# Weight granules in an fp32 encoder trunk: products with the low part of the weights moved to the end of each granule

### What does this kernel compute?

```python
for i in range(DEPTH):                       # DEPTH = 2, D_MODEL = 1024, SEQ = 256
    h = _rmsnorm(x, norm_g[i, 0]) * (1 + sc1) + sh1
    if kind == 0:
        y = _retention_mixer(h, ret_w_in[j], ret_decay_logit[j], ret_w_out[j])   # 1024 -> 6144, 2048 -> 1024
    elif kind == 1:
        y = _gmlp_mixer(h, gm_w_in[j], gm_ln_g[j], gm_ln_b[j], gm_w_s[j], gm_b_s[j], gm_w_out[j])
...
    x = x + g1 * y
    h = _rmsnorm(x, norm_g[i, 1]) * (1 + sc2) + sh2
    x = x + g2 * _grouped_moe(h, router_w, router_b, moe_w_gate_up[i], moe_w_down[i])
return _rmsnorm(x, final_g)

# in _grouped_moe, for each of 16 experts:
    gu = t @ w_gate_up[e]
    hid = jax.nn.silu(gu[:, :D_EXPERT]) * gu[:, D_EXPERT:]
    y = y + gates[:, e:e + 1] * (hid @ w_down[e])
```

### Which lines change?

In each granule the products with `w_high` come first and those with `w_low` last. TensorE waits for `high_ready` ahead of the first and for `low_ready` ahead of the second. Two places keep a single wait for `low_ready` at the start: the granule that ends a dense stage tile by tile (`last_one`), and the last granule of the last expert group. `dense_rows_first` and `dense_cols_first` are not touched, nor is any other engine. `w_used` still comes at the end of the granule.

```diff
@@ -406,15 +406,33 @@
 
 
 
+                def products(kc, t, a, w):
+
+                    for h in range(2):
+                        last = pe.matmul(ps[:, bank + apart * t + h, :], a, w[:, m % SPLIT, kc, h * 512:(h + 1) * 512],
+                                         start=not started[t, h], stop=False, skip_group_check=True)
+                        started[t, h] = True
+                    return last
+
+                if last_one:
+                    pe.wait_ge(low_ready, m + 1)
+                    for t in range(TT):
+                        for kc in range(2):
+                            products(kc, t, act_high(kc, t), w_high)
+                            products(kc, t, act_high(kc, t), w_low)
+                            ins = products(kc, t, act_low(kc, t), w_high)
+                        if t == 0:
+                            ins.then_inc(tile_done, 1)
+                    return ins
+                pe.wait_ge(high_ready, m + 1)
+                for kc in range(2):
+                    for t in range(TT):
+                        products(kc, t, act_high(kc, t), w_high)
+                        products(kc, t, act_low(kc, t), w_high)
                 pe.wait_ge(low_ready, m + 1)
-                for kc, t in ([(0, 0), (1, 0), (0, 1), (1, 1)] if last_one else [(0, 0), (0, 1), (1, 0), (1, 1)]):
-                    for a, w in ((act_high(kc, t), w_high), (act_high(kc, t), w_low), (act_low(kc, t), w_high)):
-                        for h in range(2):
-                            ins = pe.matmul(ps[:, bank + apart * t + h, :], a, w[:, m % SPLIT, kc, h * 512:(h + 1) * 512],
-                                            start=not started[t, h], stop=False, skip_group_check=True)
-                            started[t, h] = True
-                    if last_one and (kc, t) == (1, 0):
-                        ins.then_inc(tile_done, 1)
+                for kc in range(2):
+                    for t in range(TT):
+                        ins = products(kc, t, act_high(kc, t), w_low)
                 return ins
 
             def dense_rows_first(m, stage):
@@ -469,15 +487,15 @@
 
             def dense_cols(m, bank, first, k0):
 
-                pe.wait_ge(low_ready, m + 1)
-                for kc in range(2):
-                    for cc in range(8):
-                        for i, (w, a) in enumerate(((w_high, h_high), (w_high, h_low), (w_low, h_high))):
-
-                            ins = pe.matmul(ps[:, bank + cc // 2, (cc % 2) * SEQ:(cc % 2 + 1) * SEQ],
-                                            w[:, m % SPLIT, kc, cc * P:(cc + 1) * P], a[:, k0 + kc, :],
-                                            start=(first and kc == 0 and i == 0 and cc % 2 == 0), stop=False,
-                                            skip_group_check=True)
+                for w, parts in ((w_high, (h_high, h_low)), (w_low, (h_high,))):
+                    pe.wait_ge(high_ready if w is w_high else low_ready, m + 1)
+                    for kc in range(2):
+                        for cc in range(8):
+                            for a in parts:
+                                ins = pe.matmul(ps[:, bank + cc // 2, (cc % 2) * SEQ:(cc % 2 + 1) * SEQ],
+                                                w[:, m % SPLIT, kc, cc * P:(cc + 1) * P], a[:, k0 + kc, :],
+                                                start=(first and kc == 0 and w is w_high and a is h_high and cc % 2 == 0),
+                                                stop=False, skip_group_check=True)
                 return ins
 
             def rows_of_h(m):
@@ -646,14 +664,16 @@
                     def up(e, j, s):
 
                         m = m0 + s
-                        pe.wait_ge(low_ready, g * MOE_GRAN + (m + 1))
-                        for kc in range(2):
-                            k = 2 * j + kc
-                            for i, (a, w) in enumerate(((h_high, w_high), (h_high, w_low), (h_low, w_high))):
-                                for h in range(2):
-                                    last = pe.matmul(ps[:, 2 * (e % 2) + h, :], a[:, k, (g % 2) * P:(g % 2 + 1) * P],
-                                                     w[:, m % SPLIT, kc, h * 512:(h + 1) * 512],
-                                                     start=(k == 0 and i == 0), stop=(k == KC - 1 and i == 2))
+                        for w, parts in ((w_high, (h_high, h_low)), (w_low, (h_high,))):
+                            pe.wait_ge(high_ready if w is w_high else low_ready, g * MOE_GRAN + (m + 1))
+                            for kc in range(2):
+                                k = 2 * j + kc
+                                for a in parts:
+                                    for h in range(2):
+                                        last = pe.matmul(ps[:, 2 * (e % 2) + h, :], a[:, k, (g % 2) * P:(g % 2 + 1) * P],
+                                                         w[:, m % SPLIT, kc, h * 512:(h + 1) * 512],
+                                                         start=(k == 0 and w is w_high and a is h_high),
+                                                         stop=(k == KC - 1 and w is w_low))
                         last.then_inc(w_used, 1)
 
                     def turn_hid(e):
@@ -668,18 +688,31 @@
                         m = m0 + s
                         if j == 0:
                             pe.wait_ge(hid_low, g * PER_GROUP + (N_EXPERTS * layer + e + 1))
-                        pe.wait_ge(low_ready, g * MOE_GRAN + (m + 1))
-                        by_half = last_group and s == MOE_GRAN - 1
-                        for halves in ((0,), (1,)) if by_half else ((0, 1),):
+
+                        def products(w, parts, halves):
+
                             for kc in range(2):
                                 f = 2 * j + kc
-                                for i, (a, w) in enumerate(((piece_high, w_high), (piece_high, w_low), (piece_low, w_high))):
+                                for a in parts:
                                     for h in halves:
-                                        last = pe.matmul(ps[:, 4 + h, :], a[:, e % 2, f * P:(f + 1) * P],
-                                                         w[:, m % SPLIT, kc, h * 512:(h + 1) * 512],
-                                                         start=(e == 0 and f == 0 and i == 0), stop=(e == 3 and f == 3 and i == 2))
-                            if halves == (0,):
-                                last.then_inc(y_half_done, 1)
+                                        ins = pe.matmul(ps[:, 4 + h, :], a[:, e % 2, f * P:(f + 1) * P],
+                                                        w[:, m % SPLIT, kc, h * 512:(h + 1) * 512],
+                                                        start=(e == 0 and f == 0 and w is w_high and a is piece_high),
+                                                        stop=(e == 3 and f == 3 and w is w_low))
+                            return ins
+
+                        if last_group and s == MOE_GRAN - 1:
+                            pe.wait_ge(low_ready, g * MOE_GRAN + (m + 1))
+                            for h in range(2):
+                                products(w_high, (piece_high, piece_low), (h,))
+                                last = products(w_low, (piece_high,), (h,))
+                                if h == 0:
+                                    last.then_inc(y_half_done, 1)
+                        else:
+                            pe.wait_ge(high_ready, g * MOE_GRAN + (m + 1))
+                            products(w_high, (piece_high, piece_low), (0, 1))
+                            pe.wait_ge(low_ready, g * MOE_GRAN + (m + 1))
+                            last = products(w_low, (piece_high,), (0, 1))
                         last.then_inc(w_used, 1)
 
                     for s, (e, kind, j) in enumerate(MOE_ORDER):
```

### What does the profiler show before the change?

One profiled execution on the slowest core, in us unless ns is written; L12 is line 12 of the kernel. 1 busy time (PEld: TensorE's weight loads), 2 busy tenths in 40 slices (PEclk: granted clock), 3 DMA queues, 4 the chain that ended last, 5 costly groups with the idle time before them and its releaser, 6 DMA issues.

```text
span 1088.7 us, 13246 instructions
## 1 busy us (share of the span) xinstructions
PE 1032.8 (95%) x5124; PEld 857.1 (79%) x5124; DVE 902.4 (83%) x886; ACT 653.9 (60%) x544; POOL 147.1 (14%) x100
## 2 busy tenths in 40 slices
PE   1889999998999999999989999999989999999997
PEld 1888886685888888888868898989678888888885
DVE  6788878868989989899986688686879998898986
ACT  4543246444777777777765453344657776777774
POOL 0686003000000000001003244412000000000100
PEclk9999999999999999999999999999999999999999
DMA  9947888781899989999975764747449999899992
GB/s 373 418 170 316 327 333 336 289 338 39 297 365 354 393 332 365 378 362 375 420 269 219 320 265 180 307 156 308 157 175 368 350 396 355 322 390 374 373 375 90
DMA packets 48144, 335.53 MB, mean 308 GB/s; under 512 B 5450, under 2 KB 5706, under 8 KB 8656
## 3 DMA queue, kind: packets, MB, share of 16 engines
q1 hardware_dynamic: 46640, 329.90, 77.8%
q0 software_dynamic: 576, 1.60, 0.7%
q10 hardware_dynamic: 864, 3.15, 0.7%
HBM read 330.93 MB, written 4.19 MB: 308 GB/s over the span
## 4 chain that ended last, share of the span: by engine, by line
PE 77%; DVE 9%; DMA 4%; ACT 4%; POOL 3%; issue 2%; SPq 0%; DVEq 0%; ACTq 0%; POOLq 0%
PE ps L654 32%; PE ps L413 18%; PE ps L678 13%; PE ps L477 8%; DVE w_low L302 3%; DMA ring<-stream_dram 3%; ACT w_high L294 2%; DVE ring L1194 2%; PE ps L585 2%; DMA area<-decay_dist_dram 1%; PE ps L663 1%; POOL scratch L1128 1%; POOL xn L1127 1%; PE ps L802 1%; POOL xn L1130 1%
## 5 line engine op out<-in xcount | busy, mean ns | idle before, releaser
L302 DVE TENSOR_TENSOR w_low<-ring,w_high 128x2048 fp32r<-128x2048 f32 x260 | 602.8, 2325 | 112.6 <-ACT w_high L294 110.3
L294 ACT CAST w_high<-ring 128x2048 fp32r<-128x2048 f32 x260 | 496.4, 1912 | 215.3 <-DMA ring<-stream_dram 56.0
L654 PE MATMUL ps<-w_high,h_high 128*128 128x512 f32 x512 | 161.1, 396 | 3.4 <-DVE h_low L1537 3.4
L654 PE MATMUL ps<-w_low,h_high 128*128 128x512 f32 x512 | 158.3, 391 | 0.0
L654 PE MATMUL ps<-w_high,h_low 128*128 128x512 f32 x512 | 157.9, 390 | 0.0
L654 PEld LDWEIGHTS ps<-w_high,h_low 128*128 128x128 f32 x512 | 96.1, 188 | 20.7
L654 PEld LDWEIGHTS ps<-w_low,h_high 128*128 128x128 f32 x512 | 96.1, 188 | 20.6
L654 PEld LDWEIGHTS ps<-w_high,h_high 128*128 128x128 f32 x512 | 93.3, 188 | 21.4 <-DVE h_low L1537 3.8
L477 PE MATMUL ps<-h_high,w_high 128*128 128x256 f32 x304 | 87.0, 286 | 4.4 <-DVE w_low L302 3.1
L1149 POOL DMA_INDIRECT x<-y_kept_dram,back_i x4 | 10.8, 2694 | 586.8 <-DMA y_kept_dram<-scratch 586.2
L477 PE MATMUL ps<-h_low,w_high 128*128 128x256 f32 x304 | 86.8, 285 | 0.0
(11 more groups left out here) (214 smaller groups left out, 1346.0 us busy)
## 6 DMA issues: line engine op xcount, KB each, us to landing
ring<-stream_dram SPq DMA_DIRECT2D x308, 1024.0 KB, 7.2
y_kept_dram<-scratch ACTq DMA_DIRECT2D x6, 512.0 KB, 8.4
rows<-gate_bias_dram SPq DMA_DIRECT2D x4, 512.0 KB, 9.2
x<-x_dram SPq DMA_DIRECT2D x1, 1024.0 KB, 10.9
out_dram<-xn SPq DMA_DIRECT2D x2, 512.0 KB, 2.7
c_row<-c_row_dram SPq DMA_DIRECT2D x1, 512.0 KB, 4.5
area<-decay_dist_dram SPq DMA_DIRECT2D x1, 512.0 KB, 14.1
rows<-final_g_dram SPq DMA_DIRECT2D x1, 512.0 KB, 4.1
```

Of the source, the lines that this page charges most:

```text
L294: act.copy(w_high[:, m % SPLIT], ring[:, n % RING]).then_inc(high_ready, 1)
L302: dve.tensor_tensor(w_low[:, m % SPLIT], ring[:, n % RING], w_high[:, m % SPLIT].bitcast(F32), ALU.subtract).then_inc(low_ready, 1)
L654: last = pe.matmul(ps[:, 2 * (e % 2) + h, :], a[:, k, (g % 2) * P:(g % 2 + 1) * P], w[:, m % SPLIT, kc, h * 512:(h + 1) * 512], start=(k = ...
```

### What were the times without the change?

| | before |
|---|---|
| median of 3 runs | 1090.01 us (1089.83 to 1092.29) |
| profiled execution, its own time | 1090.53 us |
| its span | 1088.7 us |
| granted TensorE clock, mean | 0.994 |
| TensorE (PE) busy | 1032.8 us, 95% |
| TensorE weight load (PEld) busy | 857.1 us, 79% |
| VectorE (DVE) busy | 902.4 us, 83%; of it the subtraction (L302) 602.8 us in 260 pieces |
| ScalarE (ACT) busy | 653.9 us, 60%; of it the rounding (L294) 496.4 us in 260 pieces |
| weight stream | 308 GB/s over the span |

### What did the forecast say?

The prediction took TensorE to bound the kernel nearly everywhere the change acts; of 3.3 + 4.7 = 8.0 us of waits, 1.6 + 4.0 = 5.6 us would stay, giving 1084.5 us, range 1081.5 to 1089.0.

### Faster or slower?

Change in run time: -0.47%.

| | before | after |
|---|---|---|
| median | 1091.49 us (10 runs, 1089.83 to 1092.40) | 1086.30 us (10 runs, 1083.85 to 1088.56) |
| ratio | | 0.9953, 95% interval 0.9944 to 0.9963 |
| profiled execution, its own time | 1090.53 us | 1084.78 us |
| its span | 1088.7 us | 1083.0 us |
| granted TensorE clock, mean | 0.994 | 0.993 |

The change makes the kernel 5.1 us faster (0.47%, interval 0.37% to 0.56%).

What follows compares the result with a forecast made beforehand.

Steps and rivals of the forecast that it cites:

- TensorE bounds the kernel and only its standstill can be gained: Nearly everywhere the change acts, TensorE is busy (1032.8 of 1088.7 us); only its standstill for a low part can go.
- All seven waits go, because the high products cover the rest of the subtraction: Six waits in the experts' down products, one in the first dense stage: high products outlast the subtraction's remainder; 8.0 us.
- The experts give 4.7 us, of which 4.0 us stay: Experts' down products: six waits total 4.7 us; running ahead 0.8 us each time is likely kept mostly, counted as 4.0.
- The early wait is worth 3.3 us: First dense stage: one long wait of TensorE for the subtraction's low part goes, 3.3 us before losses.
- Half of it is lost where the chain runs over weight transfers and VectorE's conditioning work, 146 to 199 us: After the first dense stage: transfers (9.0 us from 161.47) and conditioning work needn't come earlier; of 3.3 us, 1.6 stays.
- New waits in the middle of a granule could break the overlap of weight load and product, 1109 us: About 250 new mid-granule waits each cost 0.10 us per pair: 25 us less the 6 gained; slower given 0.07.
- 5.6 us less: Whole kernel: 1.6 us kept from the first dense stage plus 4.0 us from the experts.

### Why was the prediction right in time and direction, and which of its steps failed?

The main cause of the measured outcome: TensorE no longer waits for the low part ahead of the last granule of an expert group. That happened six times and cost 0.78 us each (4.7 us in all); with the change made at those borders alone the kernel took 0.9969 of the time before (0.9958 to 0.9981), 3.4 us (2.1 to 4.6) of the 5.1 us that the whole change gains. With the new order but the old point of waiting it took 1.000 (0.9987 to 1.0012), so nothing of the gain comes from the order itself. The first dense stage, which had the longest single wait, adds 0.5 us (interval -0.5 to 1.5) when it is changed alone; TensorE then waits for GpSimd instead (1.6 us in that profile).

Point by point:

- *TensorE bounds the kernel and only its standstill can be gained.* Right. The changed kernel issues the same 5124 products, its pairs start 0.45 us apart as before, and its busy time falls only from 1032.8 to 1028.9 us.
- *All seven waits go, because the high products cover the rest of the subtraction.* Right. Nobody waits for the subtraction any more. In granule 6 (counted from 0), which had the long wait, the low part was ready at 72.03 us and the weights of the first low product were loaded at 73.98 us; at a group border it is ready 0.69 us after the granule begins and needed 1.8 us after.
- *The experts give 4.7 us, of which 4.0 us stay.* Right within the error. Between the first product of the experts and the first of their last group layer 0 takes 2.25 us less and layer 1 2.38 us less, 4.6 us in all; 4.0 of it with the borders alone. Two waits of 0.2 us elsewhere in the experts were not in the sum.
- *The early wait is worth 3.3 us.* Too small, and the trace of the kernel before could have told. After 3.1 us of idling the granted clock fell. These windows are of the kernel before (stretch, length; busy us of PE, PEld, DVE, ACT, POOL with counts; granted clock, DMA share, GB/s):

```profile
70.00:73.00 3.00, 0.07 (x1) 0.00 (x0) 2.85 (x2) 0.00 (x0) 3.00 (x3) 1.00 1.02 431
73.00:75.00 2.00, 1.82 (x14) 1.82 (x15) 2.00 (x3) 1.72 (x1) 0.77 (x2) 0.94 1.02 434
75.00:77.00 2.00, 2.00 (x11) 2.00 (x10) 2.00 (x2) 1.24 (x2) 2.00 (x1) 0.50 0.70 279
77.00:79.00 2.00, 2.00 (x14) 2.00 (x14) 2.00 (x2) 0.00 (x0) 2.00 (x1) 0.71 0.00 0
```

  At 0.50, that is 1.2 of 2.4 GHz, the granule took 7.2 us instead of 48 x 0.12 = 5.8 us. Four of the five profiles that have this wait show that stretch (the fifth, whose wait was the shortest, 1.7 us, does not); none of the six without it does. The Trainium skill, "TensorE: Matmul & The Clock Gate", section "What's actually happening", says that the clock has only these two levels and that the default one is the throttled one, which activity releases. The trace agrees: the granted clock is 0.50 or 1.00 for whole stretches, and it fell behind idle time. So at the ninth granule 4.5 us are gained in this pair of profiles, not 3.3.
- *Half of it is lost where the chain runs over weight transfers and VectorE's conditioning work, 146 to 199 us.* This is the step that failed, in place and in size. Nothing was lost in that stretch: its long transfer began 3.3 us earlier (158.15 against 161.47 us), and so did the retention's output product (196.49 against 199.82 us). The loss is at 99 to 101 us, where TensorE needs GpSimd's sum of the conditioning weights. In GpSimd's timeline before (start, us, what, idle before), the last addition ends at 101.11 us, and TensorE came to it at 102.39 us, only 1.3 us later:

```profile
92.78 2.78 POOL L1142 TENSOR_TENSOR area<-area 128x256 f32<-128x256 f32 x1
96.79 4.32 POOL L1105 TENSOR_TENSOR ada_acc<-ada_acc,ring 128x1024 f32<-128x1024 f32 x1 [1.23 <-DVE ada_acc L1186]
```

  With TensorE at 97.9 us, the same addition was late, in the changed kernel by 1.4 us and by 2.9 us in a kernel that had the change in the first dense stage alone, and three dummy products more in each routing:

```profile
94.92 4.29 POOL L1138 TENSOR_TENSOR ada_acc<-ada_acc,ring 128x1024 f32<-128x1024 f32 x1 [1.23 <-DVE ada_acc L1219]
```

```profile
96.69 4.26 POOL L1184 TENSOR_TENSOR ada_acc<-ada_acc,ring 128x1024 f32<-128x1024 f32 x1 [1.23 <-DVE ada_acc L1265]
```

  Means over the eleven profiles, five without and six with the change in this stage:

| start, us | without | with | gained |
|---|---|---|---|
| ninth granule | 85.63 | 81.72 | 3.9 |
| products on GpSimd's sum | 101.87 | 100.11 | 1.8 |
| output product of the retention | 199.24 | 197.67 | 1.6 |

  So GpSimd caps the gain. Its finish varies by 2.4 us from profile to profile (99.21 to 101.59 us), mostly because it comes to this stage at different times: its last work on the retention's decay tables ends between 62.45 and 64.21 us. Counted from there, TensorE comes to the products on GpSimd's sum after 38.8 us in the four profiles without the change whose clock fell, after 37.4 us in the fifth, and after 36.9 us in all six with the change. So the change gains 2.0 us at this place where the clock had fallen, 1.2 us of it from GpSimd's spare time and 0.8 us because GpSimd's last addition ends that much earlier, and 0.5 us where the clock had not. The profiled execution of the changed kernel shows 3.1 us here because GpSimd was 1.1 us earlier in it than in that of the kernel before (62.45 against 63.55 us); with and without the change this moment is the same in the mean (63.25 and 63.33 us). Of the 1.6 us that are left in the mean at the output product, timing the stage alone finds 0.5 us (up to 1.5), and with the dummy products in the routings of both kernels 0.3 us. What takes the last microsecond is open. No run here makes GpSimd's sum come earlier; that it is the cap is read from the waits.
- *New waits in the middle of a granule could break the overlap of weight load and product, 1109 us.* It did not happen: order and waits without the earlier start took 1.000 of the time.
- *5.6 us less.* Measured 5.1 us. The sum came near by luck, because its errors cancel: in the first stage 3.9 us were gained in the mean and not 3.3, and 2.3 to 3.4 us of them lost again and not 1.6; the experts kept 4.6 us by their stretches and not 4.0.

In the profiled execution there is one more loss. TensorE ran longer at half clock in the gather of layer 1's routing than before (the gather took 6.71 us instead of 4.99 us), and had 3.4 us at half clock at the turn into layer 1, where the profile of before had none (1.0 us later there). These windows are of the changed kernel, in the gather (same columns as above):

```profile
787.00:791.00 4.00, 3.31 (x16) 3.16 (x16) 2.60 (x18) 1.02 (x2) 0.00 (x0) 0.50 0.06 23
791.00:795.00 4.00, 3.56 (x19) 3.36 (x18) 1.39 (x3) 1.53 (x3) 0.00 (x0) 0.64 0.00 0
```

That it is a cost of the change isn't shown: the unfilled profiles, with and without the change, have 0 to 6.8 us of half clock in each routing, and filling the routings of the kernel before with three more dummy products each made it 2.1 us faster (0.9981, 0.9970 to 0.9993). With the same fillers in the changed kernel it took 0.9918 of the time of the kernel before, 6.9 us less than the filled kernel before; the intervals don't tell this from the 5.1 us without fillers. Two profiles that differ by 6 us in 1090 can carry 2.7 us of this.

### What carries over to other kernels?

Where an operand comes in two parts and the second is late, put the products of the first part ahead and wait for the second behind them: it costs nothing where the second is there already, and removes a wait as long as the first part's products last. Before counting an early gain, walk TensorE's next waits on other engines, those with zero idle too, and ask how long each releaser had been done: what passes is its spare time (here 1.3 us) and what the releaser itself comes earlier by the change (here 0.8 us). Compare two profiles from a point that the change can't touch, such as the end of another engine's earlier work, as executions differ there already (here by up to 1.8 us). A short idle time of TensorE is worth more than its length if the granted clock falls behind it (here 1.4 us more behind 3.1 us), so read the clock in the windows after each wait.

### What did the runs show of the hardware?

- TensorE's clock fell to half in gaps as short as a few microseconds and stayed there for 3.4 or 6.8 us; which gaps were hit differed between profiles of almost the same program. With three dummy products of 256 columns more in each routing no half clock stands between them and the experts, in both layers of all five profiles that had them; they gained 2.1 us in the kernel before (0.9981, 0.9970 to 0.9993). With five more ahead of the turn the first granule of layer 1 began 11.8 and 12.2 us after the last weight load of layer 0's experts, where it took 9.0 to 10.1 us without.
- GpSimd's addition of 128 x 1024 float32 took 2.4 us at 62.5 us and 4.3 us at 94.9 us in the changed kernel. In the first case VectorE had no subtraction under way, and the operations that it ran until 63.69 us had one of their two operands in PSUM. In the second it was in a run of subtractions; two of them took 6.66 us, where three in a row take 6.70 us with GpSimd idle:

```profile
94.70 6.66 DVE L302 TENSOR_TENSOR w_low<-ring,w_high 128x2048 fp32r<-128x2048 f32 x2
```

  The Trainium skill, "SBUF — State Buffer", section "SBUF: two separate sides", says that a VectorE operation with two SBUF inputs and a GpSimd operation that reads SBUF hold one shared pair of ports in turn, each for its whole instruction. The durations agree with that: also GpSimd's operation of 128 x 256 float32 that starts 0.63 us into a subtraction takes 2.78 us instead of 0.75 us (92.78 us in the kernel before, beside the subtraction from 92.15 to 94.97 us). No run here takes one of the two away to show it. It would make GpSimd's finish, the cap on the early gain, depend on how VectorE's subtractions fall.
